# A diffusion backbone's layer loop: which ring slot a weight fill takes, the order of the up tiles, and how x is loaded

### What does this kernel compute?

```python
h = x * (1.0 + sc1) + sh1                 # shift, scale, gate: SiLU(cond) @ w_mod[l] + b_mod[l]
q, k, v, p = project(h, w_in)             # 512 + 128 + 128 + 512 columns
mix = concat([attention(q, k, v), pool_mixer(p)]) @ w_out
x = layer_norm(ALPHA * x + g1 * mix)
h = x * (1.0 + sc2) + sh2
u = depthwise_conv3(h @ w_up)             # 2 * 2816 columns
a, g = split(u)
x = layer_norm(ALPHA * x + g2 * ((silu(g) * a) @ w_down))
```

### Which lines change?

Three things change, all of them order.

1. **Slot.** `fills` keeps the number of the fill that each slot holds. Among slots of equal place it takes the one filled longest ago, where it took the lowest slot number.
2. **Up tiles.** In the second half the P tiles run one ahead of the S tiles: (14,P), (15,P), (14,S), (16,P), (15,S), ... , (21,P), (20,S), (21,S).
3. **Start.** x is issued by POOL instead of SP: the eight context chunks behind the four w_mod pieces and ahead of w_q, the eight latent chunks behind w_kv and ahead of w_p, followed by the identity; POOL then waits for the sixth latent chunk before it issues w_p. SP waits for the fourth w_mod piece before it issues the tables. ScalarE modulates the context chunks, then copies the context heads, and takes the sink exponential and the even latent chunks when it comes to the first latent unit; VectorE modulates the odd latent chunks ahead of its rotary work.

```diff
-TILES += [(j, sg) for j in range(HALF, 22) for sg in 'PS']
+TILES += [(HALF, 'P')]
+for j in range(HALF, 22):
+    TILES += ([(j + 1, 'P')] if j < 21 else []) + [(j, 'S')]
...
+        def h0_of(sg, c):
+            return 'h0v' if sg == 'S' and c % 2 == 1 else 'h0'
...
         def _(e):
-            e.dma_start(out=identb[:], in_=ident_d).then_inc(S['constb'].sem, S['constb'].did('ident', 16))
+            def load_x(sg):
+                c0, n = SEG[sg][:2]
+                for c in range(8):
+                    e.dma_start(out=xT[:, c, c0:c0 + n], in_=x_in[c, :, c0:c0 + n]).then_inc(x_ld[sg][c].sem, x_ld[sg][c].did(0, 16))
+
             def fills():
-                full = {}
-                for key in ring_order():
-                    i = len(full) if len(full) < NS else min(range(NS), key=lambda j: places.get(full[j], (0, 0, 0)))
-                    full[i] = key
+                full, filled = {}, {}
+                for n, key in enumerate(ring_order()):
+                    i = n if n < NS else min(range(NS), key=lambda j: (places.get(full[j], (0, 0, 0)), filled[j]))
+                    full[i], filled[i] = key, n
...
+                    if key == ('q', 0):
+                        load_x('P')
+                    elif key == ('p', 0):
+                        load_x('S')
+                        e.dma_start(out=identb[:], in_=ident_d).then_inc(S['constb'].sem, S['constb'].did('ident', 16))
+                        e.wait_ge(x_ld['S'][5].sem, x_ld['S'][5].at(0))
                     src, w = ring_src(key)
...
         def _(e):
             e.dma_start(out=vecs[:], in_=vecs_d).then_inc(S['vecs'].sem, S['vecs'].did('all', 16))
-            for sg in 'PS':
-                c0, n = SEG[sg][:2]
-                for c in range(8):
-                    e.dma_start(out=xT[:, c, c0:c0 + n], in_=x_in[c, :, c0:c0 + n]).then_inc(x_ld[sg][c].sem, x_ld[sg][c].did(0, 16))
+            e.wait_ge(r_ld[3].sem, r_ld[3].at(('mod', 0, 3)))
...
-            for sg in 'PS':
+            def first_h(sg, chunks):
                 c0, n, _, _, cond = SEG[sg]
-                for c in range(8):
+                for c in chunks:
                     e.wait_ge(x_ld[sg][c].sem, x_ld[sg][c].at(0))
...
-            e.activation(sinkx[:], vecs[:, V_SINK:V_SINK + 32], AF.Exp).then_inc(S['sinkx'].sem, S['sinkx'].did(0))
+            first_h('P', range(8))
...
+                    if l == 0 and n == K_S:
+                        e.activation(sinkx[:], vecs[:, V_SINK:V_SINK + 32], AF.Exp).then_inc(S['sinkx'].sem, S['sinkx'].did(0))
+                        first_h('S', range(0, 8, 2))
...
             def stage_a(l):
                 if l == 0:
+                    e.wait_ge(S['coef'].sem, S['coef'].at(('start', 0)))
+                    for c in range(1, 8, 2):
+                        e.wait_ge(x_ld['S'][c].sem, x_ld['S'][c].at(0))
+                        e.tensor_scalar(out=hT[:, c, 512:1536], in0=xT[:, c, 512:1536], scalar1=cf(0, K_A1, 1, c), scalar2=cf(0, K_B1, 1, c), op0=ALU.mult, op1=ALU.add).then_inc(S['h0v'].sem, S['h0v'].did(('S', c)))
                     e.wait_ge(S['const'].sem, S['const'].at('all'))
```

More of the change, by code:

```diff
@@ L124, in end @@
         return self.ends.get(key)
-EVENTS = ('const', 'vecs', 'constb', 'mod', 'mods', 'coef', 'coefs', 'silu0', 'h0', 'proj', 'rope', 'q32', 'roped', 'rtmp', 'qcopy', 'kvst', 'vcopy',
+EVENTS = ('const', 'vecs', 'constb', 'mod', 'mods', 'coef', 'coefs', 'silu0', 'h0', 'h0v', 'proj', 'rope', 'q32', 'roped', 'rtmp', 'qcopy', 'kvst', 'vcopy',
           'border', 'pp', 'p32', 'psum', 'dT', 'pmap', 'poolT', 'kvout', 'kld', 'vld', 'sinkx', 'kzero', 'vones',
@@ L451, in wait_h @@
                     for c in range(8):
-                        e.wait_ge(S['h0'].sem, S['h0'].at((sg, c)))
+                        e.wait_ge(S[h0_of(sg, c)].sem, S[h0_of(sg, c)].at((sg, c)))
                     return
@@ L1021, in residual @@
                 else:
-                    e.wait_ge(S['h0'].sem, S['h0'].at((sg, dc)))
+                    e.wait_ge(S[h0_of(sg, dc)].sem, S[h0_of(sg, dc)].at((sg, dc)))
                     e.wait_ge(x_ld[sg][dc].sem, x_ld[sg][dc].at(0))
```

### What does the profiler show before the change?

The page is one execution under the profiler, slowest core; times in us unless marked ns, Lnnn a source line. Parts: engine busy times, 40 slices in busy tenths (PEclk is TensorE's granted clock), DMA queues, the critical chain, the costliest instruction groups (busy, mean ns, idle before and its releaser), DMA issues.

```text
span 2543.1 us, 36200 instructions; the slowest of 8 cores (2525.4 to 2543.1 us)
## 1 busy us (share of the span) xinstructions
PE 2162.3 (85%) x12432; PEld 1014.6 (40%) x12432; DVE 1502.6 (59%) x2031; ACT 1191.2 (47%) x1585; POOL 616.7 (24%) x581
## 2 busy tenths in 40 slices
PE   2588899969978979988977898996997788999895
PEld 1244344434434434433433443443443443444342
DVE  0256877237657587615665768741756568872566
ACT  1355754024637565303473675520455567550347
POOL 1021154013014025402303304520310420540220
PEclk9789899989989999998999999998998998999898
DMA  9382145255220015507421011543622101220502
GB/s 181 100 134 51 34 71 96 42 99 108 51 45 9 17 27 100 108 17 133 76 46 34 18 34 34 100 75 62 121 42 46 34 18 34 37 50 6 100 1 100
DMA packets 34128, 158.30 MB, mean 62 GB/s; under 512 B 5664, under 2 KB 11040, under 8 KB 19104
## 3 DMA queue, kind: packets, MB, share of 16 engines
q0 software_dynamic: 23120, 139.50, 31.3%
q1 hardware_dynamic: 10832, 16.49, 2.0%
HBM read 287.08 MB, written 8.39 MB: 116 GB/s over the span
## 4 chain that ended last, share of the span: by engine, by line
PE 64%; DVE 17%; issue 7%; ACT 5%; DMA 5%; SPq 1%; DVEq 0%; POOL 0%; ACTq 0%; POOLq 0%
PE ps L442 37%; PE ps L642 10%; PE ps L625 8%; DVE xT L1035 4%; DVE xT L1037 3%; PE ps L571 3%; DMA xT<-x_in 2%; DVE xT L1024 2%; DMA ring<-w_up 2%; PE ps L523 2%; SPq L387 1%; PE ps L433 1%; PE ps L542 1%; PE ps L463 1%; DVE U L953 1%
## 5 line engine op out<-in xcount | busy, mean ns | idle before, releaser
L442 PE MATMUL ps<-hT,ring 128*128 128x512 bf16 x3168 | 721.0, 387 | 93.2 <-DVE U L1066 40.5
L849 ACT ACTIVATE U<-ps,vecs 128x512 f32<-128x512 f32 (+1 forms) x352 | 338.7, 989 | 796.2 <-PE ps L642 505.1
L442 PEld LDWEIGHTS ps<-hT,ring 128*128 128x128 bf16 x3168 | 314.4, 99 | 489.4 <-issue 133.2
L1064 DVE SCALAR_TENSOR_TENSOR U<-ps,vecs,U 128x510 f32<-128x510 f32 (+1 forms) x352 | 356.5, 1013 | 241.5 <-ACT U L849 241.4
L355 POOL TENSOR_TENSOR U<-U 128x512 bf16<-128x512 f32 (+1 forms) x176 | 319.2, 1814 | 661.8 <-ACT U L854 661.8
L625 PE MATMUL ps<-U,ring 128*128 128x512 bf16 x1536 | 378.9, 394 | 17.6 <-DVE U L1066 16.9
L1066 DVE SCALAR_TENSOR_TENSOR U<-ps,vecs,U 128x510 f32<-128x510 f32 (+1 forms) x352 | 357.5, 1016 | 37.0 <-DVE U L1064 0.5
L642 PE MATMUL ps<-hT,ring 128*128 128x512 bf16 x1408 | 325.5, 386 | 44.0 <-DMA ring<-w_up 44.0
L442 PE MATMUL ps<-U,ring 128*128 128x512 bf16 x1344 | 290.9, 379 | 1.4 <-DMA ring<-w_dna 1.4
L625 PEld LDWEIGHTS ps<-U,ring 128*128 128x128 bf16 x1536 | 153.5, 101 | 210.0 <-issue 45.6
L642 PEld LDWEIGHTS ps<-hT,ring 128*128 128x128 bf16 x1408 | 137.3, 99 | 210.2 <-issue 56.6
(11 more groups left out here) (89 smaller groups left out, 1766.0 us busy)
## 6 DMA issues: line engine op xcount, KB each, us to landing
ring<-w_mod POOLq DMA_DIRECT2D x48, 1024.0 KB, 11.2
ring<-w_up POOLq DMA_DIRECT2D x44, 1024.0 KB, 9.7
ring<-w_dna POOLq DMA_DIRECT2D x16, 896.0 KB, 9.3
ring<-w_out POOLq DMA_DIRECT2D x8, 1024.0 KB, 8.7
ring<-w_dnb POOLq DMA_DIRECT2D x8, 1024.0 KB, 11.4
y<-xT SPq DMA_DIRECT2D x24, 256.0 KB, 2.0
ring<-w_q POOLq DMA_DIRECT2D x4, 1024.0 KB, 8.6
xT<-x_in SPq DMA_DIRECT2D x8, 512.0 KB, 58.8
```

Of the source, the lines that this page charges most:

```text
L442: ins = e.matmul(ps[:, 2 * s + h, :], lhs(k), rhs(k, c0 + h * 512, c0 + (h + 1) * 512), start=k == 0, stop=k == k_n - 1)
L849: e.activation(buf[:, 0:w], src, AF.Identity, bias=vecs[:, cbc + ch:cbc + ch + 1], scale=vecs[:, cwc + ch:cwc + ch + 1]).then_inc(S['ida'] ...
L1064: e.scalar_tensor_tensor(out=tv[:, :, 1:L], in0=sv[:, :, 0:L - 1], scalar=vecs[:, c_0:c_0 + 1], in1=tv[:, :, 1:L], op0=ALU.mult, op1=ALU.a ...
```

### How long did it take before?

| | us |
|---|---|
| median of 3 runs | 2545.29 (2542.5 to 2706.32) |
| the profiled execution | 2544.6 |
| its span on the slowest core (core 1) | 2543.1 |
| span of the other cores | 2525.4 to 2540.5 |
| TensorE busy, in the span | 2162.3 (85%) |
| VectorE busy | 1502.6 (59%) |
| ScalarE busy | 1191.2 (47%) |
| POOL busy | 616.7 (24%) |

### What happened to the run time?

Faster: a run takes 3.6% less time than it did.

The changed kernel takes **2448.59 us** (median of 10 runs) where the kernel before takes 2544.3 (10 runs beside them): a ratio of **0.9642 (95% 0.9613 to 0.9671)**. In some executions the cores of one die, or of both, run slower; the ratios leave these out, so a ratio here can differ from the ratio of two medians.

What follows compares the result with a forecast made beforehand. TensorE was held by 71.3 us of fill waits around the down projection, slow matmuls behind them, and a late latent start. 2544.6 − 80.7 − 15.8 = 2448 us; range 2436 to 2478.

Steps and rivals of the forecast that it cites:

- The ring: Oldest-filled slot choice around the first half of the down projection: seven fill waits and the slow matmuls behind go, −80.7 us.
- The slot walk: Fills of layers 0 to 2 traced slot by slot: w_up issued near 471 and 489, w_mod piece 8 near 507.
- the 71.3 us of waits: TensorE's waits for w_mod and w_up pieces behind the first half of the down projection, all predicted to go.
- the 9.4 for slow matmuls: First 16 matmuls behind the idle in four layers: about 5.8 us each time, falling to 3.45, so −9.4.
- The order: Context up tiles one ahead in the second half: worth 0, bounds −17 and +17 us.
- Late next: Second-half fills mod 10, up 10 and mod 11: nothing added, mod 10 having 3.7 us to spare; bounds 0 and 28.
- The start: Latent projections begin near 73.5 instead of 89.26, as x lands earlier: −15.8 us, bounds −22 and −3.
- (a): At the start, x chunks land as late as now, so only 3 us are gained: 2461; chance 0.10.
- (b): Second half runs short of fills, mod 10 comes late and 28 us come back: 2476; chance 0.10.
- (c): Age rule leaves the critical slot unchanged, mod 7 behind dna 3; only the latent start gains: 2529; chance 0.03.
- (d): Slower: granted clock falls to 1.2 GHz over one long dense stretch, 130 us more: 2578; chance 0.03.

Runs made afterwards that it cites:

- the two measures of the start above: New start alone on the kernel before: ratio 0.9957, 11 us off; new start added to the age rule, old tile order: 2459.52 to 2446.79, 12.7.
- Removing that margin: Changed kernel with the two fills that latent tile 15 releases released one latent tile later: 2477.1 us, ratio 0.9753.
- the one tie: Kernel before with age deciding only among slots released by the last latent tile of the first half: 2461.27 us profiled, ratio 0.9736.

### Why the prediction came out as it did

Forecast 2448, measured 2448.59. The rule of slots and the place of x worked as forecast. Terms inside the sum were off, and it followed the wrong core; that the number is right to 1 us is in part luck.

- **The ring, −80.7.** The slot walk holds within some 1 us: with the last w_dna issued 19.4 earlier (432.68 for 452.12), the walk's 471, 489 and 507 become 451.6, 469.6 and 487.6, and POOL issued at 450.59, 468.72 and 486.85. No new wait came. But the 71.3 us of waits were read on core 1, the slowest. Over the eight cores the w_mod group before is 62.5 to 64.2, of which 35.2 to 36.8 are the start, and the w_up group 37.5 to 45.0, on average 63.5 + 41.1 − 35.9 = 68.7. Of the 9.4 for slow matmuls 8.7 hold, as 3.45 is the distance between two starts and the 5.8 a length; from start to start the slow ones are 5.4 to 5.9. That makes 77.4 for a typical core, and the rule alone measured 77 by the mean of the eight spans.
- **The order, 0.** Right for the kernel with the rule of age; the experiment on it alone showed a way that the prediction had not listed, the slot choice in layer 3.
- **Late next.** mod 10 was given 3.7 us to spare. After, POOL issues it 9.4 behind the end of latent tile 15, as in the earlier trace rows, it lands 9.7 later, at 542.3, and is used at 545.53: 3.2. Removing that margin cost 28.
- **The start, −15.8.** The fourth w_mod piece near 34: 34.38. The context projections near 50.5: 50.34. The latent projections near 73.5: 72.95 on core 2, 71.36 on core 1, 70.73 on core 7. On these cores they begin 15.5, 17.9 and 17.3 earlier. The kernel's time fell by less, 11 to 14, in the two measures of the start above. Two terms inside were wrong. The 3.8 us of tables ahead of w_q: holding the tables back further moved the context projections by 1.8 on the mean of the eight cores, so what filled the rest of that time stays open. And VectorE's chunk takes 0.81, not the 1.24 that was borrowed from ScalarE, which moved nothing, as ScalarE's four ended last.
- **The missed step: which core is the slowest.** The sum was made on core 1 as if it stayed the slowest; core 2 is. On core 1 the span fell by 104.0, on core 2 by 86.1, and by the means of the eight spans by 93.6. The slowest core gained 98.4; the other 4.8 come from the spread, as the slowest core stood 8.6 above the mean before and 3.8 after. So 2448 is right by a cancellation: for a typical core the ring term is some 4 too large and the start 2 to 3, and the closing spread, which the sum left out, makes up for most of that. Some 3 of the 93.6 belong to this one execution of the kernel before: its first output projection begins at 220.5 on the mean of the cores, and at 217.2 to 218.3 in the three other kernels with the old start; after, it begins at 202.7.

Where core 1's extra came from shows in the stretch from the latent start to the first output projection on that core, before and then after (columns as in the windows above):

```profile
89.00:224.00 135.00, 110.72 (x1037) 59.40 (x1038) 77.78 (x138) 68.88 (x88) 24.91 (x25) 0.89 0.53 91
```

```profile
71.00:201.00 130.00, 104.20 (x1037) 56.71 (x1038) 77.49 (x138) 65.02 (x81) 24.64 (x25) 0.95 0.68 113
```

The same 1037 matmuls take 110.72 and 104.20, at a granted clock of 0.89 and 0.95. Measured on each core from its own latent start to its own first output projection, the cores 1, 3 and 7 before are at 0.89 to 0.91 and need 133.8 to 135.1 us, the others at 0.93 to 0.95 and 129.0 to 131.8. After, the cores 0, 2, 5 and 7 are at 0.93 to 0.94 and need 130.6 to 131.7, the others at 0.95 and 128.8 to 129.7. The lower clock goes with the longer stretch; which of the two is the cause, and why it is these cores, is left open.

The rivals: (a), x as late as now, falls: x lands by 66.73, and with SP's queue 11 us are gone. (b) did not happen, by 3.2 us, and is real. (c) falls: POOL issued the w_mod piece at 433.27, right behind the last w_dna piece, and the one tie carries the gain. (d) falls: core 2 has 154 us without a gap at 1.00, all eight cores read 1.00 from 431 to 499 with TensorE busy for 67.3 to 68.0 of the 68 us, and the mean clocks are 0.955 to 0.960 where 0.940 to 0.946 stood.

### What carries over to other kernels?

Where an in-order queue fills a ring of slots, look at ties: a rule that breaks them by slot number can chain three late fills through one slot, and the profile shows it as a long wait of the issuing engine that ends with a stage. Transfers that are wanted in an order did best here in one queue in that order, small tables included; before holding a transfer back further, ask when it is due. Make the sum on several cores, since the slowest core of one profile need not be the slowest of the next.

### What did the runs show of the hardware?

- The same stretch, from the latent start to the first output projection, ran at a granted clock between 0.89 and 0.95 on different cores of one execution before, in 135.1 to 129.0 us. The three cores with the lowest clock there ended last (2538.3 to 2543.1 us).
- Modulating a chunk of 128x1024 from float to bf16 takes 0.81 us on VectorE and 1.16 on ScalarE (4.62 for four). The even split was not the fastest: the latent projections began at 65.8 with VectorE alone and at 72.4 with the split.
- A wait for a late fill costs more than itself: behind 7.99 us of idle, 16 matmuls took 6.33 instead of 3.61.
